# One more U buffer, float32-to-bf16 casts in flight for V and not for U, and the large GpSimd products moved to VectorE

### Which function is being tuned?

```python
def trunk_layer(x, mods, lw, attend, h0_f, h0_b):
    h = modulated_norm(x, g_mix, sh1, sc1)
    q, k, v, xr, yg = mixer_inputs(h, w_in, conv_w, conv_b)
    o_att = attend(q, k, v, attn_sink)
    o_rnn, hf, hb = rglru_mixer(xr, yg, ...)        # (hf + hb) * gelu(yg)
    mix = concatenate([o_att, o_rnn])
    x = x + ga1 * (mix @ w_out)
    h2 = modulated_norm(x, g_ffn, sh2, sc2)
    x = x + ga2 * peer(h2, pq, psk, pu, pv)         # 16384 experts, 8 heads, top 16
...
def peer, per token:
    eid, g = product_key_top16(h2)
    act = gelu(h2 . u_tab[eid])
    return sum((g * act) * v_tab[eid])
```

### What does the change do?

There are four U buffers and not three. `CAST_U` is never true: all 64 U transfers of a pass read the scratch table, and `pool_conv` casts all 64 U pieces beforehand. `CAST_V` is true for every second of the first pass's 32 V transfers (16, before 8), so `pool_conv` casts 32 V half-pieces and not 48: its pieces stay 96 in all. The scaling of `w_out` by the gate vector (16 products of 128x1024) and the sum of the two scan directions (8 of 128x1024) go from GpSimd to VectorE. The buffer `yt` is gone; `acc` is scaled in place.

```diff
-NU = 3
+NU = 4
-CAST_U = lambda p: 0 <= p < NBLK // 2 and p % 4 == 3
-CAST_V = lambda i: 0 <= i < 2 * NCH and i % 4 == 3
+CAST_U = lambda p: False
+CAST_V = lambda i: 0 <= i < 2 * NCH and i % 2 == 1
...
-        yt = sb(esB, "yt", [128, D])
...
         (pool_unit)
-            yield PT[(u, "out", 0)] - 32
-            S.wait_ge(pool, "w_out", u)
-            S.wait_ge(pool, "m_ga", u)
-            for mc in range(KC):
-                S.then_inc(pool.tensor_tensor(out=w_out[:, mc, :], in0=w_out[:, mc, :], in1=GAb[:], op=ALU.mult), "wo", (u, mc))
-                yield PT[(u, "out", 0)] - 30 + 3 * mc
...
         def pool_rg(u, ch):
-            yield PT[(u, "rg", ch, 1, 1)] + 19.5
+            if u == 0:
+                return
+            yield PT[(u, "rg", ch, 1, 1)] + 18
...
-            S.then_inc(pool.tensor_tensor(out=rq[r0][:], in0=rq[r0][:], in1=rq[r1][:], op=ALU.add), "rg_sum", (u, ch))
...
+        def dve_wo(u):
+            yield PT[(u, "out", 0)] - 32
+            S.wait_ge(dve, "w_out", u)
+            S.wait_ge(dve, "m_ga", u)
+            for mc in range(KC):
+                S.then_inc(dve.tensor_tensor(out=w_out[:, mc, :], in0=w_out[:, mc, :], in1=GAb[:], op=ALU.mult), "wo", (u, mc))
+                yield PT[(u, "out", 0)] - 30 + 3 * mc
...
         (dve_rg)
-                yield PT[(u, "rg", ch, 1, 1)] + 22
-                S.wait_ge(dve, "rg_sum", (u, ch))
+                yield PT[(u, "rg", ch, 1, 1)] + (18 if u == 0 else 20)
+                S.wait_ge(dve, "rg_dve", ("scan", u, ch, 1))
+                if u == 1:
+                    S.wait_ge(dve, "rnn_c", (ch, 1))
+                S.then_inc(dve.tensor_tensor(out=rq[r0][:], in0=rq[r0][:], in1=rq[ring(u, ch, 1)][:], op=ALU.add), "rg_dve", ("sum", u, ch))
+                yield PT[(u, "rg", ch, 1, 1)] + (20 if u == 0 else 22)
+                S.wait_ge(dve, "rg_dve", ("sum", u, ch))
...
         (dve_end)
-            S.then_inc(dve.tensor_tensor(out=yt[:], in0=acc[:, k, :], in1=GAf[:], op=ALU.mult), "y_ga", t)
+            S.then_inc(dve.tensor_tensor(out=acc[:, k, :], in0=acc[:, k, :], in1=GAf[:], op=ALU.mult), "y_ga", t)
```

More of the change, by code:

```diff
@@ L734, in pool_rg @@
                                "rnn_c", (ch, dr))
-            if u == 1:
-                S.wait_ge(pool, "rnn_c", (ch, 1))
-            r0, r1 = ring(u, ch, 0), ring(u, ch, 1)
-            S.then_inc(pool.tensor_tensor(out=rq[r0][:], in0=rq[r0][:], in1=rq[r1][:], op=ALU.add), "rg_sum", (u, ch))
         def pe_unit():
@@ L1439, in pool_block @@
             if n % 2 == 0 and CAST_U(p):
-                S.wait_ge(pool, "umm", 2 * (p - NU) + 1)
+                if p >= NU:
+                    S.wait_ge(pool, "umm", 2 * (p - NU) + 1)
                 if CAST_U(p - NU):
@@ L1446, in pool_block @@
             if n % GC in (1, 5) and CAST_V(i):
-                S.wait_ge(pool, "vmm", last_piece((i - 3) // 2, (i - 3) % 2))
+                if i >= 3:
+                    S.wait_ge(pool, "vmm", last_piece((i - 3) // 2, (i - 3) % 2))
                 if CAST_V(i - 3):
@@ L1745, in dve_block @@
                     if ch > 0:
-                        S.wait_ge(dve, "y_ga", (ch // NCH - 1) * TPG + k)
+                        S.wait_ge(dve, "y_add", (ch // NCH - 1) * TPG + k)
                     S.then_inc(dve.tensor_copy(out=a, in_=psY[n % 2]), "vev", n)
@@ L1760, in dve_end @@
             S.wait_ge(dve, "c_gfb")
-            if t > 0:
-                S.wait_ge(dve, "y_add", t - 1)
-            S.then_inc(dve.tensor_tensor(out=yt[:], in0=acc[:, k, :], in1=GAf[:], op=ALU.mult), "y_ga", t)
+            S.then_inc(dve.tensor_tensor(out=acc[:, k, :], in0=acc[:, k, :], in1=GAf[:], op=ALU.mult), "y_ga", t)
             S.wait_ge(dve, "y_ga", t)
             S.wait_ge(dve, f"xf{t % 4}", t)
-            S.then_inc(dve.tensor_tensor(out=xf[t % 4][:], in0=yt[:], in1=xf[t % 4][:], op=ALU.add), "y_add", t)
+            S.then_inc(dve.tensor_tensor(out=xf[t % 4][:], in0=acc[:, k, :], in1=xf[t % 4][:], op=ALU.add), "y_add", t)
             yield AT_END(g, k) - 0.5
@@ L1804, in dve_program @@
         def dve_program():
-            interleave(dve_mods(), *[f(u) for u in (0, 1) for f in (dve_main, dve_out, dve_norm2, dve_att)],
+            interleave(dve_mods(), *[f(u) for u in (0, 1) for f in (dve_main, dve_wo, dve_out, dve_norm2, dve_att)],
                        *[dve_rg(u, ch) for u in (0, 1) for ch in range(4)], dve_wk(),
```

### What does the profiler show before the change?

One profiled execution on the slowest core, in us unless ns is written; L12 is line 12 of the kernel. 1 busy time (PEld: TensorE's weight loads), 2 busy tenths in 40 slices (PEclk: granted clock), 3 DMA queues, 4 the chain that ended last, 5 costly groups with the idle time before them and its releaser, 6 DMA issues.

```text
span 3006.4 us, 44768 instructions; the slowest of 8 cores (2972.4 to 3006.4 us)
## 1 busy us (share of the span) xinstructions
PE 2595.0 (86%) x13305; PEld 1235.6 (41%) x13305; DVE 1909.7 (64%) x5550; ACT 979.8 (33%) x1602; POOL 249.0 (8%) x357
## 2 busy tenths in 40 slices
PE   6777777764365999989899999999999999999997
PEld 2322235322233444444444445544445554444443
DVE  0153224898983779887377899838799973433334
ACT  2335434455434113443211244421134442211111
POOL 0222121211310000000000000000000000000000
PEclk8888768885597999999999999999999999999998
DMA  7979965999699968989866678876557887866662
GB/s 237 154 125 172 160 162 134 125 127 152 127 174 226 251 190 217 231 244 261 237 203 197 172 209 244 263 232 201 182 163 232 246 252 213 244 192 185 203 186 95
DMA packets 247642, 587.53 MB, mean 195 GB/s; under 512 B 14896, under 2 KB 148688, under 8 KB 217840
## 3 DMA queue, kind: packets, MB, share of 16 engines
q1 hardware_dynamic: 207840, 415.47, 48.3%
q0 software_dynamic: 39568, 169.20, 29.0%
HBM read 560.30 MB, written 158.37 MB: 239 GB/s over the span
## 4 chain that ended last, share of the span: by engine, by line
PE 64%; DMA 14%; DVE 12%; issue 6%; ACT 2%; SPq 1%; POOL 0%; DVEq 0%; ACTq 0%; POOLq 0%
PE pp_psX L1521 24%; PE pp_psY L1532 24%; DMA sb_U<-u_scr 4%; PE pp_psW L1510 3%; PE pp_psS L1488 3%; PE pp_psX L774 2%; DMA gate_scr<-sb_Wst 2%; PE pp_psW L523 2%; DMA sb_U<-peer_ut 2%; PE pp_psX L758 2%; DMA sb_wqT<-w_qT 2%; PE pp_psX L803 1%; PE pp_psY L889 1%; DMA sb_wr<-w_in 1%; DMA sb_wk<-wk_scr 1%
## 5 line engine op out<-in xcount | busy, mean ns | idle before, releaser
L1521 PE MATMUL pp_psX<-sb_h2T,sb_U 128*128 128x512 bf16 x4096 | 976.2, 382 | 44.0 <-DMA sb_U<-u_scr 43.7
L1532 PE MATMUL pp_psY<-sb_V,sb_P 128*128 128x512 bf16 x4096 | 967.9, 379 | 10.7 <-DVE sb_acc L1750 9.6
L1575 ACT ACTIVATE sb_gl<-pp_psX 128x512 bf16<-128x512 f32 x512 | 305.2, 597 | 1182.1 <-PE pp_psX L1521 1170.3
L1521 PEld LDWEIGHTS pp_psX<-sb_h2T,sb_U 128*128 128x128 bf16 x4096 | 393.3, 98 | 491.2 <-issue 59.1
L1532 PEld LDWEIGHTS pp_psY<-sb_V,sb_P 128*128 128x128 bf16 x4096 | 392.1, 98 | 453.7 <-issue 20.3
L1737 DVE TENSOR_TENSOR sb_P<-sb_gl,sb_Wc 128x512 bf16<-128x512 bf16 x512 | 215.0, 420 | 472.0 <-ACT sb_gl L1575 316.4
L1750 DVE TENSOR_TENSOR sb_acc<-pp_psY,sb_acc 128x512 f32<-128x512 f32 x480 | 328.4, 684 | 156.3 <-PE pp_psY L1532 153.4
L1567 ACT ACTIVATE sb_Wst<-pp_psW 128x512 bf16<-128x512 f32 x512 | 300.4, 596 | 329.4 <-PE pp_psW L1510 274.0
L1510 PE MATMUL pp_psW<-sb_hotA,sb_hotB 128*128 128x128 bf16 x2048 | 208.8, 228 | 40.7 <-ACT sb_Wst L1567 27.7
L1510 PEld LDWEIGHTS pp_psW<-sb_hotA,sb_hotB 128*128 128x128 bf16 x2048 | 159.3, 101 | 154.8 <-issue 64.8
L1725 DVE TENSOR_TENSOR sb_hotB<-sb_iota,sb_ijgT 128x1024 bf16<-128x1024 bf16 x256 | 177.9, 695 | 38.6 <-PE pp_psW L1510 38.4
(11 more groups left out here) (181 smaller groups left out, 2175.1 us busy)
## 6 DMA issues: line engine op xcount, KB each, us to landing
sb_U<-u_scr SPq DMA_DIRECT2D x240, 512.0 KB, 6.9
sb_V<-v_scr SPq DMA_DIRECT2D x120, 1024.0 KB, 6.8
gate_scr<-sb_Wst POOLq DMA_DIRECT2D x64, 1024.0 KB, 10.3
sb_Wc<-gate_scr SPq DMA_DIRECT2D x64, 1024.0 KB, 13.9
sb_wm<-w_mod SPq DMA_DIRECT2D x24, 1024.0 KB, 12.0
u_scr<-peer_ut POOLq DMA_DIRECT2D x48, 512.0 KB, 27.2
v_scr<-peer_vt POOLq DMA_DIRECT2D x48, 512.0 KB, 24.1
sb_wk<-wk_scr SPq DMA_DIRECT2D x16, 1024.0 KB, 12.4
```

What stands on the lines that cost most here:

```text
L1521: mm = pe.matmul(psX[n % 2][:], lhsT=U[n // 2 % NU][:, n % 2, kc, :], rhs=h2T[g % 2][:, kc, :], start=(kc == 0), stop=(kc == KC - 1))
L1532: mm = pe.matmul(psY[n % 2], lhsT=P[ch % 2][:, b, k * 128:(k + 1) * 128], rhs=V[(2 * ch + half) % 3][:, b, :], start=(b == 0), stop=(b == ...
L1575: S.then_inc(act.activation(out=gl[n % 3][:], in_=psX[n % 2][:], func=AF.Gelu_apprx_tanh), "gelu", n)
```

### How long did it take before?

| | |
|---|---|
| median of 3 runs | 3015.85 us |
| profiled execution, its own time | 3007.43 us |
| its span (slowest core, core 1) | 3006.4 us |
| spans of the eight cores | 2972.4 to 3006.4 us |
| PE, DVE, ACT, POOL busy | 2595.0, 1909.7, 979.8, 249.0 us |

### What did the forecast say?

The prediction took TensorE as the bound in the expert passes, except the first, which waits for U. From 3015.85 us it took 44 us for the first pass and added 8 us for VectorE's arithmetic: 2980 us, range 2954 to 3008 us.

### Did it help?

The edit saved 1.1% of the run time.

The changed kernel takes 2986.66 us (median), against 3015.85 us: 29 us less, a ratio of 0.9893 with a 95% interval of 0.9858 to 0.9929. The prediction said 2980 us, with a range of 2954 to 3008 us.

The account below looks back on a forecast made before the run.

Parts of the forecast that it names:

- The first pass gains about 44 us: First expert pass: TensorE's waits for U mostly go, and lost clock with them, about 44 us gained.
- the 13 us at the start: Start of the first expert pass: some 13 of the 18.7 us wait for U go, U3 being asked for early.
- the 23.7 us: Later in the first expert pass: nearly all of TensorE's 23.7 us wait for U goes, through longer lead.
- The third term, the clock: First expert pass: granted clock lost behind idle times returns, near 10 us, of which 7 us were taken.
- That the change takes the cast out of SyncE's list: First expert pass: the U cast leaves the 29 us row of cast, write-out and next U load.
- I charge 8 us net: Mixer part: VectorE takes over 24 operations, 14.6 us of them in unit 1; a net cost of 8 us.
- The sum: Whole kernel: 3015.85 us less 44 us in the first pass plus 8 us for the arithmetic, 2980 us.
- The way to the other side: VectorE paces unit 1 and first routing, costing about 25 us; first pass returns only 15 us: 3026 us; no separate chance.

Follow-up runs that it names:

- dead products: Changed kernel with GpSimd's unit 1 products put back as work into a tile nobody reads, VectorE keeping the real ones: 2988.87 us, ratio 0.9941.

### Why the total was right and the steps were not

**Measured.** 29 us, a ratio of 0.9893 [0.9858, 0.9929]. The main cause is double, and each half was measured by itself. The arithmetic off GpSimd, with all else as before, gave about 14 us (2994.05 and 2995.87 us against a median of 3009.47 us): VectorE's instructions are no longer stretched by GpSimd's, and the part ahead of the expert passes ends earlier, by 14.7 us on the mean core (mean over the eight cores), of which 9.4 us arise where those instructions stand or behind them. The fourth U buffer with the new casts, and the arithmetic still on GpSimd, gave 20 us (ratio 0.9933), 10.7 us of it in the first expert pass of the mean core. Of the buffer and the casts, the buffer is what counts: added to the moved arithmetic without the new casts, it made the first pass 11.5 us shorter, and the kernel was as fast as the whole change (0.9897).

**"The first pass gains about 44 us": the term was mis-sized.** It gained 11.9 us on the slowest core and 5.8 us on the mean core. The prediction had TensorE's waits for U go nearly whole (23.7 us late in the pass, 13 of the 18.7 us at its start), and 7 us of lost clock with them. The waits went from 42.4 to 33.3 us. Two terms failed outright. First, the 13 us at the start: the wait there rose to 22.0 us, since the first V cast is now issued 0.5 us behind the load that opens the expert part and ahead of the first U transfer, which lands after 15.1 us and not 10.8. The fourth U load is not the reason: with four buffers and no cast in the pass the first gelu comes 16.6 us after the start, with the cast 23.3 us. Secondly, the 23.7 us: the lead was compared with the row of cast, way out and load, 29 us (of the way out, only the 4.3 us of its issue on SyncE stand in that row), as if a U load took the same time always. With the DMA engines at a share of 0.99 it took 26 to 32 us alone, against a lead of some 23 us, and four waits of together 11.2 us stayed, three of them in blocks 96 to 127 of the pass. The third term, the clock, went the way forecast, from 0.97 to 0.99 between 1010 and 1490 us. The waits account for 9.2 of the 11.9 us on the slowest cores, so that the clock and all else gave some 3 us, and not 7.

**That the change takes the cast out of SyncE's list: read rightly, but with the fourth buffer it was worth nothing more.** The trace of the kernel before bears the diagnosis out: each of the four transfers that TensorE waited for from 1010 to 1490 us stood behind a U cast and was issued 5.9 to 8.8 us after its buffer was free. But with four buffers and the old U casts kept, the kernel was as fast (0.9897): the longer lead covers the hold. What taking the casts out would give with three buffers, no run shows. Nor did exchanging U casts for V casts take load from the DMA engines: the bytes stayed the same, as the prediction itself said, and it should have drawn the conclusion. Only a kernel without casts in the pass ran blocks 48 to 127 at the second pass's pace, and that one was 1.3% slower than the kernel before, as its casts made the mixer part 92 us longer than in the changed kernel.

**"I charge 8 us net" for the arithmetic on VectorE: wrong in sign.** The mixer part ended 4.1 us earlier on the slowest core, 9.3 on the mean one. The prediction added 14.6 us of work in unit 1 to an engine that is nearly full. It put at nothing that a large GpSimd operation stretches VectorE's instructions beside it: 0.68 us became 4.86 us. That was 22.8 us per core, nearly all in unit 1, so there the move took away more than it added: between two fixed instructions of ScalarE around unit 1's products, 48.3 us became 37.2 us. Putting nearly the same time back on GpSimd tells why: with dead products 256 and 768 wide VectorE was 12.3 us busier over the run, and the expert part started 12.0 us later, than with 128x4 operations (25.8 and 23.3 us on GpSimd). The page before had the sign of it: two instructions of one form on VectorE, `hotA` and `hotB`, with means of 733 and 695 ns, where the third stood at 683.

**The sum** was 36 us and the medians are 29 us apart: the gain of the first pass was put too high, the arithmetic's on the wrong side, and the errors cancelled. That the total came so near was luck. The way to the other side that the prediction named, VectorE setting the pace of unit 1, did name the right engine: in unit 1's attention TensorE waits for VectorE, at most 15.8 us before and 10.5 us once VectorE was relieved.

**What stays open.** The traces of the slowest cores explain 20.8 of the 29 us; the kernel before was profiled in an execution of 3007.43 us, 8 us under its median, and in later executions its medians were 3009.47 and 3004.4 us. With the buffer and the casts alone the mean core gains 16.4 of the 20 us: 3.6 in the mixer part, where nothing is known to explain it, 10.7 in the first pass, 2.1 behind. The first 740 us of the mixer part took up to 8.2 us more or less in kernels that are the same up to there, without a known reason. No kernel kept the products on GpSimd and moved the sums alone, so their shares are known only from the stretched time, some 17 and 6 us.

### What carries over to other kernels?

Before arithmetic is left on GpSimd because VectorE is full, look in the timeline at VectorE's instructions that run beside it: when one takes several times the median of its form, GpSimd's operation costs VectorE time too, and moving it over can cost VectorE little or nothing. How much depends on what runs beside it: unit 1's twelve large operations, 29 us on GpSimd, stretched VectorE's instructions by 22.8 us, the dead products by 12.3 us for 25.8, unit 0's twelve by 0.1 us. When a transfer is late, compare the lead of its buffers with its time to landing in the busiest stretch, not with its median over the run (here medians of 7.4 us in one stretch and 17.6 us in the busiest, and 32 us at worst on this core). Here, at a DMA share of 0.87 and more in the first pass, another buffer helped, and another choice of which transfers are casts, at the same bytes, did not. The 16 V casts beside TensorE's work cost the first pass 27.7 us here on the mean core (574.2 against 546.5 us without), while the same casts put into the mixer part, which had a DMA share of 0.91 already, made that part 92 us longer.

### What did the runs show of the hardware?

Two GpSimd products of 128x1024, together 4.24 us, held up a VectorE comparison of two SBUF tiles past their end: 4.86 us and not 0.68. On the slowest core of the kernel before, the VectorE instructions so stretched have two large SBUF inputs (`hotA`, `hotB`, `eq`), but for one `tensor_scalar` of 128x1024 (2.39 us and not 0.80); those that read PSUM (`otok`, 0.42 us) and those of the top-k search (0.28 and 0.29 us) kept their time beside the same products. GpSimd operations of 128x4 held up none, with 23.3 us of them in unit 1. And an expert pass that has its data in time is very steady: from the gelu of block 48 to that of block 127 it took 307.0 us in the first pass without casts, and 307.3 and 307.5 us in the second passes of the changed kernel and of the one before.
